# A token tile of the embedding projection in the norm's gap, and state outputs for four state tiles at once

**Profiler page.** How to read it: one execution, slowest core, us unless ns; L and a number is a source line. 1 busy time by engine, 2 the same in 40 slices (tenths; PEclk the granted TensorE clock), 3 DMA queues, 4 the chain that set the end, 5 groups by cost and what they waited for, 6 DMA issues and landing times.

```text
span 2649.1 us, 33525 instructions
## 1 busy us (share of the span) xinstructions
PE 2177.1 (82%) x13608; PEld 1313.8 (50%) x13608; DVE 894.8 (34%) x1510; ACT 676.3 (26%) x1188; POOL 247.3 (9%) x236
## 2 busy tenths in 40 slices
PE   7997666777666767766767699999999999899998
PEld 6763222221222212222212388775887788776886
DVE  5453000000000000000000288584665666565664
ACT  3432000000000000000000155412555555544544
POOL 2110000000000000000000098051000000040000
PEclk8998666655666556566567799999999999899999
DMA  5148999999999999999999935521654354233540
GB/s 207 48 159 352 425 424 426 426 426 425 425 425 425 425 426 425 425 425 425 426 425 426 395 143 191 190 88 71 263 190 179 142 186 173 111 135 120 190 178 17
DMA packets 80438, 754.01 MB, mean 285 GB/s; under 512 B 9864, under 2 KB 10025, under 8 KB 16937
## 3 DMA queue, kind: packets, MB, share of 16 engines
q1 hardware_dynamic: 78920, 750.21, 69.3%
q10 hardware_dynamic: 1440, 2.75, 0.3%
HBM read 751.88 MB, written 1.05 MB: 284 GB/s over the span
## 4 chain that ended last, share of the span: by engine, by line
PE 49%; DMA 41%; DVE 5%; SPq 3%; issue 1%; ACT 1%; DVEq 0%; POOL 0%; PEldq 0%; POOLq 0%; ACTq 0%; PEld 0%
DMA ring<-in_w_gate 35%; PE ps L1548 12%; PE ps L1561 9%; PE ps L1550 6%; DMA ring<-in_w_down 4%; PE ps L1246 3%; SPq L1207 2%; PE ps L428 2%; PE ps L1843 2%; PE ps L2055 2%; PE ps L2214 1%; DMA ring<-in_w_up 1%; PE ps L1493 1%; PE ps L1870 1%; PE ps L957 1%; PE ps L977 1%
## 5 line engine op out<-in xcount | busy, mean ns | idle before, releaser
L1246 PE MATMUL ps<-ring,arena 128*32 128x352 f32 x3072 | 464.9, 754 | 169.2 <-DMA ring<-in_w_gate 89.6
L1548 PE MATMUL ps<-hsplit,w 128*128 128x512 f32 x1408 | 500.4, 398 | 0.0
L1550 PE MATMUL ps<-hsplit,w 128*128 128x256 f32 x1408 | 394.9, 280 | 0.0
L1246 PEld LDWEIGHTS ps<-ring,arena 128*32 128x32 f32 x3072 | 110.9, 152 | 513.4 <-DMA ring<-in_w_gate 185.6
L1289 ACT ACTIVATE arena<-ps 128x352 f32<-128x352 f32 x32 | 13.1, 461 | 1140.8 <-PE ps L1246 1140.8
L1548 PEld LDWEIGHTS ps<-hsplit,w 128*128 128x128 f32 x1408 | 264.5, 188 | 64.4
L1301 DVE TENSOR_TENSOR arena<-arena,ps 128x352 f32<-128x352 f32 x32 | 15.3, 518 | 803.3 <-ACT arena L1289 803.3
L1550 PEld LDWEIGHTS ps<-hsplit,w 128*128 128x128 f32 x1408 | 265.8, 189 | 3.1
L1561 PE MATMUL ps<-w,hidsplit 128*128 128x512 f32 x1056 | 255.4, 391 | 0.0
L1626 DVE TENSOR_TENSOR w<-ring,w 128x1024 fp32r<-128x1024 f32 x176 | 227.8, 1298 | 28.3 <-ACT w L1584 28.2
L1561 PEld LDWEIGHTS ps<-w,hidsplit 128*128 128x128 f32 x1056 | 192.1, 188 | 40.8
(11 more groups left out here) (409 smaller groups left out, 2475.2 us busy)
## 6 DMA issues: line engine op xcount, KB each, us to landing
ring<-in_w_gate SPq DMA_DIRECT2D x96, 1408.0 KB, 35.0
ring<-in_w_up SPq DMA_DIRECT2D x96, 1408.0 KB, 35.1
ring<-in_ffn_w SPq DMA_DIRECT2D x88, 1536.0 KB, 6.6
work<-in_w_down SPq DMA_DIRECT2D x64, 1536.0 KB, 36.5
ring<-in_w_down SPq DMA_DIRECT2D x32, 1536.0 KB, 35.5
work<-in_w_up SPq DMA_DIRECT2D x32, 1408.0 KB, 33.2
work<-in_w_gate SPq DMA_DIRECT2D x32, 1408.0 KB, 34.5
ring<-in_w_down SPq DMA_DIRECT2D x32, 1024.0 KB, 34.2
```

Source lines behind the costliest of these rows:

```text
L1246: last = pe.matmul(k.ps[32 * g:32 * g + CAP, 2 * w + half, 0:FH], k.xin[:, kk, 0:CAP] if first_one else xe[:, kk, :], slot(k, base + n)[:, ...
L1548: pe.matmul(k.ps[:, bank(c, w), :], k.w13[:, b, w, 0, kk, :], k.hsplit[:, :, kk, :], start=(kk == 0), stop=False, skip_group_check=True)
L1550: last = pe.matmul(k.ps[:, bank(c, w), 0:S], k.w13[:, b, w, 1, kk, :], k.hsplit[:, 0, kk, :], start=False, stop=(kk == DK - 1), skip_group ...
```

**Timings so far.**

| what | value |
|---|---|
| time, median of 3 runs (lowest to highest) | 2649.97 us (2649.24 to 2652.69) |
| the profiled execution: its own time, its span | 2650.84 us, 2649.1 us |
| TensorE busy, share of the span | 2177.1 us, 82% |
| VectorE, ScalarE, GpSimd busy | 894.8, 676.3, 247.3 us |
| chain that ended last, by engine | TensorE 49%, DMA 41%, VectorE 5% |
| projection, L2045, 32 passes of 128x128 by 512 | 18.1 us, mean 727 ns |
| outputs, L1864, 128 passes of 128x32 by 256 | 11.5 and 4.9 us |
| expert down products with four column groups, L1269, 1536 passes of 128x32 by 256 | 111.7 us |
| granted TensorE clock, 2045 to 2055 us and 2055 to 2060 us | 0.51, 0.96 of full |
| 1740 to 1775 us (s5): TensorE, VectorE, GpSimd busy | 34.48, 33.71, 25.51 of 35 us |

**Computes.**

```python
for i in range(2):
    h = layer_norm(ALPHA * h + 0.5 * swiglu(h, ...), ...)
    # layer 0: short convolution beside a state-space mixer (s5); layer 1: sparse attention
    h = layer_norm(ALPHA * h + mix, ...)
    h = layer_norm(ALPHA * h + 0.5 * swiglu(h, ...), ...)
    h = h + (p[i] @ ple_w_proj[i]) * sigmoid(h @ ple_w_gate[i])     # "ple": embedding projection, gated

# s5, on u of 256 tokens x 512 channels, 32 groups of 16 channels and 64 complex states:
bu = einsum('blgc,gpc->blgp', u, bb)                # complex
s  = scan over tokens: s[l] = a * s[l-1] + bu[l]     # complex
y  = einsum('blgp,gcp->blgc', s_re, c_re) - einsum('blgp,gcp->blgc', s_im, c_im)
```

**Patch.** The projection is pulled out of `ple` into a function of its own. Its token tile 0 is now computed at the end of the feed-forward stage before, between that stage's last product and the transposes of its norm; tile 1 stays at the start of `ple`. Since the projection occupies banks 4 and 5 (then 6 and 7), the norms of these two stages put their transposes into banks 0 to 3. In the s5 stage the outputs of two groups are computed together, after every second group, four tiles in four column groups; the products have four buffers instead of three, and the waits are set to that.

```diff
--- before.py
+++ after.py
@@ -1413,8 +1413,9 @@
 
 
 
-    def __init__(self, k, sums_done, sums_before, factor):
+    def __init__(self, k, sums_done, sums_before, factor, bank=4):
         sem = k.sem
+        self.bank = bank
         self.k, self.sums_done, self.sums_before, self.factor = k, sums_done, sums_before, factor
         self.u = k.norms
         k.norms += 1
@@ -1433,7 +1434,7 @@
                 pe.wait_ge(self.normed[t], 2 * self.u + half + 1)
                 for j in range(4):
                     kk = 4 * half + j
-                    last = pe.transpose(k.ps[:, 4 + 2 * t + half, j * P:(j + 1) * P], k.x[:, t, kk * P:(kk + 1) * P], k.ident)
+                    last = pe.transpose(k.ps[:, self.bank + 2 * t + half, j * P:(j + 1) * P], k.x[:, t, kk * P:(kk + 1) * P], k.ident)
                 last.then_inc(self.turned, 1)
 
     def copy(self, engine, write, banks):
@@ -1443,7 +1444,7 @@
             for j in range(4):
                 kk = 4 * half + j
                 g, b = (fix(k, n)[:, DK * self.u + kk:DK * self.u + kk + 1] for n in ("ln_g", "ln_b"))
-                write(k.hT[:, kk, t * P:(t + 1) * P], k.ps[:, 4 + 2 * t + half, j * P:(j + 1) * P], g, b)
+                write(k.hT[:, kk, t * P:(t + 1) * P], k.ps[:, self.bank + 2 * t + half, j * P:(j + 1) * P], g, b)
 
     def scalar(self, act):
         k = self.k
@@ -1505,7 +1506,7 @@
     return loads
 
 
-def ffn(k, u, base, slots=SLOTS, beside=None):
+def ffn(k, u, base, slots=SLOTS, beside=None, project=None):
 
 
 
@@ -1516,7 +1517,7 @@
      hidden_high, hidden_split, sums_done) = (
         sem(f"ffn_{s}") for s in ("h_high", "h_split", "w13_high", "w2_high", "w13_split", "w2_split", "pair_done", "silu_put", "hidden_put", "hidden_high", "hidden_split",
                                   "sums_done"))
-    norm = NormAndTurn(k, sums_done, 2 * ST * u, 0.5)
+    norm = NormAndTurn(k, sums_done, 2 * ST * u, 0.5, bank=0 if project else 4)
     silu = area(k, 0, 2 * S, n=2)
     hidden = area(k, 2 * S, 2 * S, n=2)
     sums = area(k, 4 * S, 2 * S, n=2)
@@ -1575,6 +1576,8 @@
                 pair(c + 1)
             down(c)
         pe.drain().then_inc(sums_done, 2)
+        if project:
+            project(pe, 0)
         norm.tensor(pe)
 
     def scalar(act):
@@ -1814,7 +1817,7 @@
     gates = work(k, 0, 3072, j=4, n=3)
     cosT, sinT = s5_phases(k)
     mag = s5_small(k)(2)
-    prods = [work(k, 8192, 2048, n=4, i=2), work(k, 10240, 2048, n=4, i=2), area(k, 8704, 2048, n=4, i=2)]
+    prods = [work(k, 8192, 2048, n=4, i=2), work(k, 10240, 2048, n=4, i=2), area(k, 8704, 2048, n=4, i=2), work(k, 3072, 2048, n=4, i=2)]
     conv_w = fix(k, "conv_w2")
     out_done = sem("out_done")
     norm = NormAndTurn(k, out_done, 2 * ST, 1.0)
@@ -1855,15 +1858,14 @@
             last.then_inc(q["input_done"], 1)
 
         def outputs(j):
-            pe.wait_ge(q["s_put"], 2 * (j + 1))
-            pe.wait_ge(q["s_put_dve"], 2 * (j + 1))
+            pe.wait_ge(q["s_put_dve"], 2 * (j + 2))
+            pe.wait_ge(q["s_put"], 2 * (j + 2))
             for at, (n, part) in enumerate(((0, 1), (0, 3), (1, 0), (1, 2))):
-                for i in range(2):
-                    tile = 2 * j + i
-                    r = 32 * (tile % 4)
-                    last = pe.matmul(y_bank(tile // 4, slice(r, r + 32)), cT[:, n, tile // 4, r:r + 32],
-                                     prods[j % 3][:, part, i, :], start=(at == 0), stop=(at == 3))
-            last.then_inc(q["y_done"], 1)
+                for i in range(4):
+                    r = 32 * i
+                    last = pe.matmul(y_bank(j // 2, slice(r, r + 32)), cT[:, n, j // 2, r:r + 32],
+                                     prods[(j + i // 2) % 4][:, part, i % 2, :], start=(at == 0), stop=(at == 3))
+            last.then_inc(q["y_done"], 2)
 
         def out_part(t, half, kk):
             w = slot(k, n_out + kk // 3)[:, (kk % 3) * D + half * 512:(kk % 3) * D + (half + 1) * 512]
@@ -1891,7 +1893,8 @@
             for _ in range(2 if j % 2 == 0 else 1):
                 column(at)
                 at += 1
-            outputs(j)
+            if j % 2:
+                outputs(j - 1)
         pe.wait_ge(q["v_parts"], 4 * 8)
         residual(k, pe, fix(k, "seed1"))
         for n in range(n_out, n_out + 3):
@@ -1961,15 +1964,15 @@
         def turn_back(j):
             c, sn = phases(j)
             dve.wait_ge(q["input_done"], j + 1)
-            if j >= 3:
-                dve.wait_ge(q["y_done"], j - 2)
+            if j >= 4:
+                dve.wait_ge(q["y_done"], 2 * (j // 2) - 2)
             bre, bim = (k.ps[:, 2 * (j % 2):2 * (j % 2) + 2, n * S:(n + 1) * S] for n in range(2))
             for n, (x, y) in enumerate(((bre, c), (bim, sn), (bim, c), (bre, sn))):
-                dve.tensor_tensor(prods[j % 3][:, n], x, y, ALU.mult).then_inc(q["v_parts"], 1)
+                dve.tensor_tensor(prods[j % 4][:, n], x, y, ALU.mult).then_inc(q["v_parts"], 1)
 
         def scan(j):
             c, sn = phases(j)
-            part = prods[j % 3]
+            part = prods[j % 4]
             for n in range(2):
                 dve.wait_ge(q["v_put"], 2 * j + n + 1)
                 for i in range(2):
@@ -2021,7 +2024,27 @@
     return Stage(tensor, scalar, vector, gpsimd)
 
 
-def ple(k, u, base, out=None):
+def projection(k, base):
+
+
+    n_proj = base + 3
+    p_sb = slot(k, n_proj)[:, 2 * D:2 * D + 2 * S].rearrange("p (k s) -> p k s", k=2)
+    proj_done = k.sem("ple_proj_done")
+
+    def project(pe, t):
+        if t == 0:
+            pe.wait_ge(k.ready(n_proj), k.use.mark[n_proj])
+        for half in range(2):
+            for kk in range(PLE // P):
+                last = pe.matmul(k.ps[:, 4 + 2 * t + half, :], p_sb[:, kk, t * P:(t + 1) * P],
+                                 slot(k, n_proj)[:, kk * D + half * 512:kk * D + (half + 1) * 512],
+                                 start=(kk == 0), stop=(kk == PLE // P - 1))
+            last.then_inc(proj_done, 1)
+
+    return project
+
+
+def ple(k, u, base, project, out=None):
 
     sem = k.sem
     proj_done, gate_done, sig_put, part_put, turned, x_put, stored = (
@@ -2034,18 +2057,9 @@
     w_parts = lambda kk: (k.gate_high[kk // 4][:, kk % 4], low[:, 3 * Ring.slot_of(base + kk // 3) + kk % 3])
     raw = lambda kk: slot(k, base + kk // 3)[:, (kk % 3) * D:(kk % 3 + 1) * D]
     sig = area(k, 1024, 2048, n=4)
-    n_proj = base + 3
-    p_sb = slot(k, n_proj)[:, 2 * D:2 * D + 2 * S].rearrange("p (k s) -> p k s", k=2)
 
     def tensor(pe):
-        pe.wait_ge(k.ready(n_proj), k.use.mark[n_proj])
-        for t in range(ST):
-            for half in range(2):
-                for kk in range(PLE // P):
-                    last = pe.matmul(k.ps[:, 4 + 2 * t + half, :], p_sb[:, kk, t * P:(t + 1) * P],
-                                     slot(k, n_proj)[:, kk * D + half * 512:kk * D + (half + 1) * 512],
-                                     start=(kk == 0), stop=(kk == PLE // P - 1))
-                last.then_inc(proj_done, 1)
+        project(pe, 1)
         for kk in range(DK):
             pe.wait_ge(h_split, h_before + kk + 1)
             pe.wait_ge(w_split, w_before + kk + 1)
@@ -2520,11 +2534,11 @@
         add(ffn_weights(k, n, t["ffn_w"][2 * i + j]), ffn(k, 2 * i + j, n, **beside))
         return n + FC
 
-    def add_ple(i, n, out=None):
+    def add_ple(i, n, project, out=None):
         new = weights_in_slots(k, n, t["ple_w_gate_2"][i], 3, D)
         k.use.landing(n + 3, 2)
         new += [(n + 3, [(slot(k, n + 3, 2 * D), t["ple_proj"][i]), (slot(k, n + 3)[:, 2 * D:2 * D + 2 * S], t["pT"][i])])]
-        add(new, ple(k, i, n, out))
+        add(new, ple(k, i, n, project, out))
         return n + 4
 
     n = add_ffn(0, 0, base, slots=NARROW, beside=Phases(k, t["s5_params"]))
@@ -2535,8 +2549,9 @@
     new += weights_in_slots(k, n + S5_SLOTS, t["ab_w_out_2"][0], 3, D)
     k.use.hold(range(NARROW, SLOTS), n + S5_SLOTS - 1)
     add(new, conv_s5(k, n))
-    n = add_ffn(0, 1, n + S5_SLOTS + 3)
-    n = add_ple(0, n)
+    n += S5_SLOTS + 3
+    project = projection(k, n + FC)
+    n = add_ple(0, add_ffn(0, 1, n, project=project), project)
     n = add_ffn(1, 0, n)
     new = []
     for i in range(C_SLOTS):
@@ -2544,8 +2559,9 @@
         new.append((n + i, [(slot(k, n + i, DK * C_WIDTH[i]), t[f"c_w_{i}"])]))
     new += weights_in_slots(k, n + C_SLOTS, t["c_w_out_2"][0], 3, D)
     add(new, sparse_attention(k, n, t["causal"], t["positions"]))
-    n = add_ffn(1, 1, n + C_SLOTS + 3)
-    add_ple(1, n, out)
+    n += C_SLOTS + 3
+    project = projection(k, n + FC)
+    add_ple(1, add_ffn(1, 1, n, project=project), project, out)
     return loads, stages
```

**Forecast.** Stages run one after the other, each place of the change bounded by its own stage. Projection 6.4 us plus state outputs 1.2 us gave 7.6 us less: 2642.6 us, range 2639.8 to 2646.8.

**After the run.** Change in run time: -0.54%.

The kernel after took 2637.39 us (median of 6 runs, 2636.57 to 2642.63), against 2653.28 us for the kernel before in the same six rounds. The ratio is 0.9946, 95% interval 0.9934 to 0.9957, so 14 us less (11 to 18); the two medians alone lie 15.9 us apart. The forecast was 2642.6 us, a fall of 7.6 us.

What follows compares the result with a forecast made beforehand.

Steps and rivals of the forecast that it cites:

- the bulk of the span keeps its instructions: Expert stage and four feed-forward stages: instructions and transfers stay as before; no time was put on them in the sum.
- The projection's term: Opening of each `ple`: eight passes fewer at 0.43 us, 3.4 us; 3.2 us net for each of two, 6.4 us together.
- The give-back at the norm's end: Norm ahead of `ple`: transposes start some 1.2 us later, ScalarE's copies end near 2051.0 instead of 2050.86, 0.2 us lost.
- The term of the state outputs: s5 scan: 32 passes in four column groups take about 1.92 us, VectorE's two waits for TensorE go, 1.2 us saved.
- The feared losses: Norm's end 1.2 us later, `ple` passes at half clock (saving only 1.9), residual and output projection opened cold (3 us): 2652 us.

**Why the prediction was wrong.**

The direction was right and the size was not: forecast was a fall of 7.6 us with 2639.8 us as the lowest likely time, measured were 2637.39 us and a ratio of 0.9946 (0.9934 to 0.9957), 14 us. (7.6 us off the 2649.97 us of before is 2642.4, and the forecast said 2642.6.)

**The main cause of the fall.** Two thirds of what the traces show, 9.1 of 13.3 us, come from where the code changed: eight passes of the projection left the opening of each `ple` stage (8.72 to 4.70 us and 8.21 to 4.53 us), and the s5 stage lost 1.8 us. The other 4.3 us come from TensorE running at 2.4 instead of 1.2 GHz in more of the later, unchanged stages: where they open, and once near the end of the attention stage.

**The step that failed: "the bulk of the span keeps its instructions", taken to mean that it keeps its time.** This term stood at nothing and came to 4.3 us. Two feed-forward openings and the attention stage were shorter by 1.14, 1.62 and 2.12 us. The residual, the matmuls that open the third feed-forward stage, had the same 32 passes and the same idle time ahead of it (1.76 and 1.77 us), and ran at a granted clock of 0.55 before and 1.00 after. What this depends on is when the stage begins in relation to the clock's own changes. With four matmuls of unused work added to the otherwise unchanged kernel before (1.8 us), the passes of the second feed-forward stage's residual fell from 6.75 to 3.81 us, the attention stage from 87.84 to 85.68 us, and the kernel was faster, ratio 0.9987 (0.9978 to 0.9996). With the same matmuls added to the kernel after, its ratio rose from 0.9946 to 0.9983. That the added work or the new outputs do it by themselves is ruled out: in five traces of four kernels the second feed-forward stage began 332.6 to 332.9 us behind the start of the second block and opened in 6.40 to 6.51 us, and one of the four had both the outputs and the added work; two kernels in which it began at 331.6 to 331.7 us opened it in 5.36 and 5.37 us, and one at 334.4 us in 3.57 us. The added work was always matmuls; a delay without work wasn't tried. For a given program these openings repeated: a second trace of the kernel before had them within 0.1 us. The traces show with it that the second block starts at the same place in relation to the clock: over its first 5 us the mean granted clock was 0.57 in both, and 0.55 to 0.58 in all eight traces, though it started anywhere from 1517.79 to 1522.03 us. The Trainium skill, "TensorE: Matmul & The Clock Gate", section "What's actually happening", says that the hardware watches TensorE's activity in a window that is free-running and "doesn't reset when your kernel starts", so that the transition depends on where in it the first matmul lands. By that rule a shift alone changes an opening, and the traces agree. The same section calls the extent run-variable; here it did not vary between two traces of one program, whose second blocks started at the same place in relation to the clock's rise. Why they did stays open.

**The projection's term was too small, 3.4 us an opening instead of 4.0 and 3.7.** The eight passes taken out were priced at the full clock (0.43 us each), with the slow passes at the start thought unchanged. In the kernel after three to four passes of each opening were slow (0.85 us apart) and the rest fast, where before it had been five in the first `ple` and four in the second. That isn't because the gap was filled: with tile 0 computed in the gap and once more in `ple`, the openings took 8.26 and 9.50 us and the kernel its old time (1.0004, 0.9995 to 1.0012). It is again the moment at which the stage begins: with only the 1.8 us of unused work added, the first `ple` of the kernel before opened in 9.24 instead of 8.72 us, and the second `ple` of the kernel after in 6.07 instead of 4.53 us. With the projection alone moved the ratio was 0.9970 (0.9959 to 0.9980), and the forecast for this part, 6.4 us, lies in that interval (5 to 11 us).

**The give-back at the norm's end was right.** Forecast 0.2 us each; from the last product to the start of `ple` it was 8.46 and 8.45 us before, 8.64 and 8.64 after. The transposes began behind the projection, but the first eight ran in 1.04 instead of 1.78 us.

**The term of the state outputs in the s5 stage was small by half a microsecond, 1.2 instead of 1.8.** That four column groups take 32 passes in the time of 16 with two was right (1.93 and 1.92 us), and VectorE's two waits for TensorE (0.56 and 0.59 us) went; GpSimd's last product ended 1.42 us earlier in the stage. Left out was the end of the stage: before, the last outputs waited for TensorE's own column (until 1804.88, when GpSimd's last product, from 1801.50 for 2.88 us, had ended at 1804.38), and they now start 0.14 us after GpSimd's last product instead of 0.50. The rows of before, then of after:

```profile
1801.50 2.88 POOL L2019 TENSOR_TENSOR work<-work,ring 128x512 f32<-128x512 f32 x2 [4.80 <-DVE work L1980]
...
1804.88 1.92 PE L1864 MATMUL ps<-work,arena 128*32 128x256 f32 x16
```

```profile
1799.62 2.88 POOL L2022 TENSOR_TENSOR work<-work,ring 128x512 f32<-128x512 f32 x2 [4.80 <-DVE work L1983]
...
1802.64 0.41 PE L1866 MATMUL ps<-arena 128*32 128x256 f32 x2 [0.53 <-POOL work L2022]
```

**The feared losses.** TensorE did idle longer in the scan, 5.42 us ahead of the third group of outputs, and its 32 passes there took 3.64 us at a granted clock of 0.50 instead of 1.93; VectorE worked on without a wait for TensorE there, and nothing was lost. The idle time ahead of the last group was only 0.53 us.

What stays open: with the outputs alone the kernel was faster by 8.5 us (5 to 12) in its runs, where its one trace shows 4.9 us in the second block; and the work added to the kernel after cost 10 us in the runs (6 to 14) and 5.1 in the trace. The first block ended anywhere from 1517.8 to 1522.0 us in eight traces, without any change to it, and which part of the openings differs in executions without a trace wasn't measured.

**What to carry to other kernels.**

Price each place of a change from its own rows, then add a band for TensorE's clock at every later stage opening that follows an idle time: here 1.8 us of added work changed the rest of the second block by 5.1 us down in one kernel and 3.2 us up in the other, of 2650. Before crediting a small gain to an edit, look for the difference in stages that the edit doesn't touch, and try the same edit with a microsecond or two of unused work beside it: if the gain changes by more than the work added, it belongs to the moment, not to the edit. Work that doesn't depend on a norm can go into the norm's gap, here at a price of 0.2 us; what pays is its absence later, not the fuller gap.

**What the runs showed of the hardware.**

- Adding 1.8 us of matmuls made a kernel of 2650 us faster by 3.4 us (1 to 6): an idle time of 1.54 us of TensorE was followed by passes at a granted clock of 0.50 in one program and 1.00 in the other, as these windows of the kernel before and of the one with work added show.

```profile
1851.00:1854.50 3.50, 3.26 (x15) 3.29 (x16) 2.42 (x4) 3.28 (x7) 0.00 (x0) 0.50 1.00 428
```

```profile
1855.20:1858.70 3.50, 3.25 (x29) 3.28 (x30) 2.42 (x4) 3.27 (x7) 0.00 (x0) 1.00 1.01 432
```

- These openings repeated within 0.1 us between two traces of one program whose second blocks began 3.3 us apart. In all eight traces the mean granted clock over the first 5 us of that block was 0.55 to 0.58, whenever it began.
- After 33 us of dense work on TensorE an idle time of 1.76 us was followed by passes at a granted clock of 0.55 in one kernel; after 29 us of work and 1.77 us they ran at 1.00 in another.
- Float32 matmuls of 128x32 by 256 in four column groups passed at 1.93 us for 32, those in two column groups at 1.92 us for 16.
